# Top-2-of-8 experts with seven widths of token block instead of five

### What does this kernel compute?

```python
def moe_swiglu(h, w_router, b_router, w1, w3, w2):
    logits = h.astype(jnp.float32) @ w_router.astype(jnp.float32) + b_router.astype(jnp.float32)
    top_v, top_i = lax.top_k(logits, TOP_K)              # TOP_K = 2, N_EXPERTS = 8
    gates = jax.nn.softmax(top_v, axis=-1)
    comb = jnp.sum(jax.nn.one_hot(top_i, N_EXPERTS, dtype=jnp.float32) * gates[..., None], axis=-2)
    y = jnp.zeros_like(h)
    for e in range(N_EXPERTS):                           # w1, w3: 1024 x 1408; w2: 1408 x 1024
        y = y + comb[..., e:e + 1] * swiglu(h, w1[e], w3[e], w2[e])
    return y
```

### What was edited?

The list of widths gets two entries below its first one. Nothing else differs: `by_width` and `expert` are unchanged and now emit seven copies for each expert instead of five, the new ones (128 and 136 columns) ahead of the one of 144, and two more compares stand on the way to the narrowest.

```diff
-WIDTHS = [144, 160, 176, 208, NW]
+WIDTHS = [128, 136, 144, 160, 176, 208, NW]
```

### Where does the old version spend its time?

How to read it: one execution, slowest core, us unless ns; L and a number is a source line. 1 busy time by engine, 2 the same in 40 slices (tenths; PEclk the granted TensorE clock), 3 DMA queues, 4 the chain that set the end, 5 groups by cost and what they waited for, 6 DMA issues and landing times.

```text
span 1674.0 us, 26732 instructions
## 1 busy us (share of the span) xinstructions
PE 1548.1 (92%) x11956; PEld 1463.9 (87%) x11956; DVE 477.0 (28%) x804; ACT 371.9 (22%) x622; POOL 416.6 (25%) x224
## 2 busy tenths in 40 slices
PE   7699989999999999999998975999999998999992
PEld 4399879899999999998997954999999988999992
DVE  1457662500111011226986231011110110010115
ACT  2321252322221222223225221111111110010114
POOL 0358135332343334424923302000000000000005
PEclk9899999999999999999999997999999998999995
DMA  7646242554343332333534083879789793748644
GB/s 234 190 130 174 76 126 82 176 168 127 86 124 119 101 101 61 104 125 104 156 97 126 6 288 128 274 272 323 244 270 330 271 306 117 247 151 303 221 140 176
DMA packets 291576, 286.76 MB, mean 171 GB/s; under 512 B 8109, under 2 KB 283199, under 8 KB 291414
## 3 DMA queue, kind: packets, MB, share of 16 engines
q1 hardware_dynamic: 203286, 230.23, 41.8%
q10 hardware_dynamic: 84400, 42.51, 9.2%
q0 software_dynamic: 3760, 12.09, 1.9%
HBM read 266.45 MB, written 19.07 MB: 171 GB/s over the span
## 4 chain that ended last, share of the span: by engine, by line
PE 87%; DVE 5%; DMA 3%; SPq 2%; issue 2%; ACT 1%; POOL 1%; POOLq 0%; ACTq 0%; DVEq 0%
PE PP L783 36%; PE PP L1109 22%; PE PP L1121 11%; PE PP L824 7%; PE PP L796 3%; PE PP L757 2%; PE PP L768 1%; DMA adaw<-in_w_ada 1%; PE PP L1080 1%; PE PP L1091 1%; DVE mem L1584 1%; DVE mem_r L1578 1%; PE PP L957 1%; DMA mem<-in_w_ada 1%; SPq L508 1%
## 5 line engine op out<-in xcount | busy, mean ns | idle before, releaser
L783 PE MATMUL PP<-hT_r,mem_r 128*128 128x260 f32 x2624 | 435.4, 285 | 4.6 <-DVE xT L1596 3.2
L639 POOL TENSOR_TENSOR mem_r<-mem,mem_r 128x1024 fp32r<-128x1024 f32 (+1 forms) x108 | 317.8, 2959 | 471.6 <-ACT mem_r L1237 471.2
L1109 PE MATMUL PP<-big,mem 128*128 128x144 f32 (+2 forms) x2816 | 375.2, 296 | 13.2 <-issue 12.4
L1109 PEld LDWEIGHTS PP<-big,mem 128*128 128x128 f32 x2816 | 372.9, 192 | 14.1 <-issue 12.8
L783 PEld LDWEIGHTS PP<-hT_r,mem_r 128*128 128x128 f32 x2624 | 363.7, 188 | 11.6 <-issue 7.7
L783 PE MATMUL PP<-mem_r 128*128 128x260 f32 x1312 | 263.8, 283 | 0.0
L783 PEld LDWEIGHTS PP<-mem_r 128*128 128x128 f32 x1312 | 201.8, 188 | 0.0
L1121 PE MATMUL PP<-big,mem 128*128 128x144 f32 (+2 forms) x1408 | 193.5, 294 | 0.0
L1121 PEld LDWEIGHTS PP<-big,mem 128*128 128x128 f32 x1408 | 186.6, 190 | 0.0
L739 POOL DMA_INDIRECT mem<-y_by_expert,place x10 | 9.5, 949 | 617.2 <-SPq L586 614.4
L824 PE MATMUL PP<-adaw,cs 128*9 128x128 f32 x1280 | 148.3, 274 | 14.0 <-DMA adaw<-in_w_ada 9.1
(11 more groups left out here) (237 smaller groups left out, 1064.9 us busy)
## 6 DMA issues: line engine op xcount, KB each, us to landing
mem<-in_w_moe SPq DMA_DIRECT2D x48, 1536.0 KB, 8.7
mem<-in_w_moe SPq DMA_DIRECT2D x32, 1408.0 KB, 8.8
adaw<-in_w_ada ACTq DMA_DIRECT2D x80, 512.0 KB, 5.0
mem<-in_w_dense SPq DMA_DIRECT2D x20, 1024.0 KB, 5.4
mem<-in_w_in SPq DMA_DIRECT2D x16, 1024.0 KB, 5.6
mem<-in_w_moe SPq DMA_DIRECT2D x16, 1024.0 KB, 7.0
mem<-in_w_dense SPq DMA_DIRECT2D x16, 704.0 KB, 4.7
mem<-in_w_out SPq DMA_DIRECT2D x8, 1024.0 KB, 5.1
```

The lines of the kernel that those rows point to most:

```text
L639: pool.tensor_tensor(r_(raw), raw, read_(hi), ALU.subtract).then_inc(w_lo, 1)
L783: mm = pe.matmul(PP[q][:, h, 0:HT], r_(w[:, k, :]), r_(x[:, k, HT * h:HT * h + HT]), start=(i == 0 and w is wh and x is hi), stop=(i == le ...
L1109: mm = pe.matmul(PP[w][:, f % 2, 0:n], raw[:, w, k, :], hn[:, k, 0:n], start=(k == 0), stop=(k == KD - 1))
```

### How long did it take before?

| | us |
|---|---|
| median of 3 runs | 1671.34 |
| lowest, highest | 1670.86, 1680.17 |
| the profiled execution's own time | 1675.75 |
| its span in the profile | 1674.0 |
| TensorE busy (PE) | 1548.1 (92%) |
| L1109 (w1, w3), PE busy | 375.2 |
| L1121 (w2), PE busy | 193.5 |
| share of the chain that ended last: PE L1109, PE L1121 | 22%, 11% |

### What happened to the run time?

The kernel needs nearly the same time, 0.38% less.

| | before | after |
|---|---|---|
| median of 20 runs, us | 1671.94 (1668.18 to 1683.05) | 1666.68 (1663.08 to 1676.03) |
| span of the profiled execution, us | 1674.0 | 1662.4 |
| its own time, us | 1675.75 | 1664.16 |
| PE busy, us | 1548.1 | 1529.7 |
| L1109 and L1121, PE busy, us | 375.2 and 193.5 | 365.3 and 185.4 |

The ratio of the two is 0.9962, with a 95% interval of 0.9947 to 0.9977: faster, but by 0.4% and not by the 1.4% that was forecast. The time lies inside the stated range of 1632 to 1670 us, near its slow end, and in the stretch of "within 1%".

What follows compares the result with a forecast made beforehand. The prediction took TensorE's columns to bound the experts' stage. It summed 1671 - 34 (columns) + 10 (jumps) + 2 (waits for weights) = 1649 us, with the likeliest case at 1648 us and a range of 1632 to 1670 us.

Steps and rivals of the forecast that it cites:

- within 1%: Whole kernel: the case of a time within 1% of the kernel before, chance 0.27.
- TensorE's columns set the time of the stage: Experts' stage: TensorE is busy without a gap (68.20 of 68.20 us for expert 2), so its columns set the time.
- Four or five experts fit 128, and one or two lie between 129 and 144: Six lighter experts: 4.5 at 128 columns save 7.0 us each, 0.7 at 136 save 3.5 each, 34 us.
- the strongest way to the other side: Experts' stage: only two of six fit 128, four take 136 and 144 with 10 us gaps; about 1697 us.
- The time from record to record falls by 0.00083 us a column down to 128: Experts' records: the slope between 160 and 144 columns holds to 128, saving about 7.0 us per expert of 528 records.
- An expert that jumps over narrower copies to its own pays 3 to 10 us: Start of an expert taking 136 or 144 columns: idle under "issue", 3 to 10 us each.
- Expert 6 may pay up to 7 us more because it jumps over three copies instead of one: Start of expert 6: up to 7 us more; with the other jumps about 10 us together.
- About 2 us of waits for weights, because shorter experts ask more of the DMA engines: Narrow experts: cut to 61.2 us, each needs 0.94 of the DMA engines; a few waits, some 2 us in sum.
- More compares cost nothing: Compares ahead of the copies: a handful of instructions each, with no cost that could be sized from the rows.

### Why the prediction missed: right mechanism, wrong mix of experts

The main cause of the small gain is that three experts (1, 3 and 4) now reach their copy by an unhinted jump over the narrower ones, and pay 21.8 us for it: 6.7, 8.4 and 6.6 us more than the same experts in a run that differs only in that the chosen copies lie directly behind the compares. The narrower columns gave 24.2 us. That run took 0.9779 of the time of the kernel before on its chip, where the changed kernel took 0.9962 on its own; the stage of the experts was 31.2 us shorter (555.02 us against 586.20).

In the traces before and after, the sum comes out as follows, for the stage of the experts (596.15 us before, 586.20 after). What a jump costs is the expert's time less its time in the run just named:

| | us |
|---|---|
| columns: three experts at 128 save 5.74 each, two at 136 save 3.51 each | -24.2 |
| jumps of experts 1, 3 and 4, new | +21.8 |
| jump of expert 5 (11.7 before, 7.0 after) | -4.7 |
| jump of expert 6 (2.8 before, 2.4 after) | -0.4 |
| rest, expert 0 (clock at its start) | -2.4 |
| sum | -9.9 |

The rest of 2.4 us isn't the change's: the kernel before with 128 empty instructions put ahead of the experts ran the first 352 records, at 144 columns too, in 43.36 us instead of 45.77. Without it the sum is -7.5 us. The medians differ by 5.3 us, less than this pair of profiles; the profiled run of the kernel before was 3.8 us above its median and that of the changed kernel 2.5 us below.

Narrower columns and new jumps nearly cancel (-24.2 + 21.8 = -2.4 us). Most of the gain is therefore the 4.7 us of expert 5, which the forecast didn't have and whose cause is open. Without them the median would be some 1671 us, an estimate (1666.68 + 4.7): next to no gain, and just outside the stated range of 1632 to 1670 us. That the time fell inside it was luck. Against the forecast of 22 us, the columns gave 9.8 us less, the jumps took 11.4 us more, the weights took 2 us less, and expert 5 gave 4.7 us that were not in it: 7.5 us are left.

Point by point:

- **TensorE's columns set the time of the stage: right down to some 131 of them.** Computing 128 instead of 144 columns for six experts, with the five copies of before, took 1642.87 us against 1676.37, and each expert shortened by just what its records shortened.
- **Four or five experts fit 128, and one or two lie between 129 and 144: this step failed.** The forecast went from an average of 112 to 120 tokens per expert to how many of the six lighter experts fit. Three fit 128, two 136, and one needed 144. At the forecast's own prices (7.0 us saved by an expert at 128 columns, 3.5 us at 136) that mix gives 28 us instead of 34. And it doubles the number of new jumps: three, where 1.5 were reckoned. All jumps together were put at 10 us and took 21.4 (21.8 and -0.4 of expert 6). The forecast named nearly this mix, with two experts at 128 instead of three, as the strongest way to the other side, but left it out of its sum.
- **The time from record to record falls by 0.00083 us a column down to 128: wrong, and this term was mis-sized.** It does so to 136, where records follow each other in (33.53 - 0.28) / 287 = 0.1159 us. At 128 they take (32.32 - 0.28) / 287 = 0.1116 us instead of 0.109, and in one run with 112 columns the 288 records took 32.31 us, the same. So below about 131 columns (where the slope reaches 0.1116) something other than the moving columns sets the pace. An expert at 128 saved 5.7 us and not 7.0; three of them are 3.9 us of the miss. The forecast's ground, transposes that follow each other in about 0.11 us, was too coarse for this. The loading of the 128 x 128 weights may be the floor, since it keeps its size when the columns fall, but no run changed it, so that is not shown. The Trainium skill, "TensorE: Matmul & The Clock Gate", section "LDWEIGHTS (loading the stationary operand)", gives the nanoseconds of a load as its columns divided by 1.2, from which 106.7 ns for 128 columns is an estimate. The floor in these traces is 111.6 ns from record to record, 5 ns above it.
- **An expert that jumps over narrower copies to its own pays 3 to 10 us: right in kind and in size.** Experts 1, 3 and 4 paid 6.6 to 8.4 us in the changed kernel, and 5.2 to 8.7 us when the same seven copies computed at least 144 columns. In the changed kernel the gap ahead of the first record was 3.6 to 5.0 us of it; the rest came behind the gap, where the granted clock was 0.50 for 3 to 6 us, and for expert 3 as a second stop after 11 records. The forecast had read the gaps and not the slow start, though the kernel before shows it at expert 5: 13.10 us for 64 records that take 11.42 us without the gap.
- **Expert 6 may pay up to 7 us more because it jumps over three copies instead of one: did not happen.** It paid 2.4 us against 2.8. With only the width of 136 added it jumped over two copies and paid 6.8 us. So the number of copies jumped over isn't what sizes a gap; what does is open.
- **About 2 us of waits for weights, because shorter experts ask more of the DMA engines: did not happen.** Not one appeared, even when the narrowest of the five copies of before computed 128 columns, with four experts of 62.5 us in a row and the DMA engines 0.92 busy at 313 GB/s.
- **More compares cost nothing: right.** With seven copies and all of them at 144 columns or more, experts 2 and 7 took 68.20 and 66.87 us, as in the kernel before.

That the place of the chosen copy makes the wait is shown: it goes away when the copies are moved and nothing else. That TensorE waits for code not yet loaded is inferred, as the profile names no releaser. Three things point to it: the place matters; the instruction queue moves more packets the more experts jump (102 with none, 107 with two, 109 with three, 115 with five); and the jumps to the next expert, hinted half a product ahead, cost nothing in the kernels before and after. One gap doesn't fit: with 136 alone added, expert 2 waited 2.67 us though its copy lay directly behind the compares. No run put a hint ahead of the unhinted jumps, which would be the direct test.

The Trainium skill, "Runtime: NRT & Kernel Launch", section "Instruction fetch mechanics", says that a taken branch to a target outside the two pages that the engine currently holds must fetch the target's page before execution can go on. The traces agree as to the unhinted jumps: 3.6 to 5.0 us idle ahead of experts 1, 3 and 4. The same section counts in blocks of 16 KiB, and here too 1.88 MB in 115 packets is 16.3 KB a packet.

Open stays why the gap ahead of expert 5 is 9.5 to 10.1 us in all four programs with five copies (the one moved by 128 instructions too) and 3.6 to 3.9 us in the three with six or seven copies and a jump among experts 1 to 4 before it. The shorter gap and the clock behind it gave the change its 4.7 us.

### What carries over to other kernels?

When code is chosen at run time by size, the choice has a price of its own: here 5 to 9 us for each of the three experts that newly had to jump, and 2.4 to 11.7 us over all jumps. A new size pays only if what its users save is more than what it puts on those that now have to jump over it. So count the cases, from the data and not from an average. That the commonest size belongs directly behind the compares follows from the jumps' price, but putting five experts there at 136 columns took 0.9950 of the time before, against 0.9962 with seven widths, so it isn't shown to pay. A finer size is worth nothing once another limit is reached: 112 columns took as long as 128.

### What was not expected of the hardware?

- A gap can cost more than its length: after 4.94 and 3.60 us idle in the changed kernel TensorE came back at a granted clock of 0.50 and needed 1.6 and 2.9 us more for the 64 records at 136 columns (9.22 and 10.45 us against 7.58).
- The length of the gap alone didn't tell what clock followed. After 2.17 to 2.77 us idle ahead of expert 6 it was still 1.00 in six programs. But with six copies 2.67 us idle ahead of expert 2 were followed by 0.50 from the first record on, and 3.81 us idle ahead of expert 3 by 1.00 for about 1 us and by 0.50 only then.
- One jump can stop TensorE twice: for 5.03 us and 0.21 us in the changed kernel, or 3.61 and 2.51 us with seven copies of at least 144 columns, with 11 records between.
- With six copies an expert whose copy lies directly behind the compares had a gap of 2.67 us too, so falling through was no guarantee.
- float32 records with 128 x 128 weights didn't follow each other faster than every 0.1116 us, whatever the columns from 128 down to 112.
